# Query products, probability parts and gate biases in another order in an eight-core decoder block

## The chip, the cores and the metric

The kernel runs on the 8 cores of one Trainium2 chip; cores 0 to 3 are die 0 and cores 4 to 7 are die 1. All cores run the same program, each on its own 64 of the 512 tokens, and none sends anything to another. The metric is device time in microseconds of the slowest core, and lower is better.

## The reference

One decoder block, float32, 512 tokens of width 1024:

```
p = x @ W_in                       # h, b, c, q, k, v and two gates
conv  = b * conv3_causal(c * h)
attn  = rmsnorm((softmax(q1 k1) - lam * softmax(q2 k2)) v)      # 8 heads, partial rotary
m = sig(g_conv + gate_b) * (conv @ P_conv) + sig(g_attn + gate_b) * (attn @ P_attn)
x1 = LayerNorm(alpha * x + m @ W_o)
# PEER: per token and head, scores against 2 x 128 sub keys of the queries x1 @ w_pq,
# the 16 best of each, of their 256 sums the 16 best: 16 experts e of 16384
y = sum_e softmax(s)_e * gelu(u_tab[e] . x1) * v_tab[e]
out = LayerNorm(alpha * x1 + y)
```

## The kernel before

Every weight of the block comes as a panel of 128x1024 float32 (512 KB), in one fixed order, through a ring of 24 slots that the SyncE queue (SP) fills, two panels a transfer. A slot is filled again when TensorE has counted up `used` for the panel that lay in it. TensorE works through the panels in program order. Each engine has one instruction stream in program order, so a wait holds up all that stands behind it. PSUM banks of products (`proj`) and of transposes (`turn`) are used in turn, two of each: `wait_free(name)` waits until the bank's former content was read, and `wait_read(name)` until a named content was.

**Keys 6 and 7** (`mixers`). `key(head)` computes all 512 tokens of one key head from high and low float32r parts. VectorE's `rotate_key` (L775) applies the rotary turn: a shuffle out of the bank (L782), a product out of the bank (L783, which sets the bank free), and a product and a sum within SBUF (L788, L793). `turn_probs(pair)` transposes the attention weights of two heads. ScalarE's `probs_high` (L650) writes their rounded part `aT_hi` and VectorE's `probs_low` (L831) the rest, `aT_lo`, which sets the transposes' bank free. `rows_high` (L655) writes the rounded part of a panel of x rows and GpSimd (POOL, L408) the rest. TensorE goes on with `conv_part(0)` (L467): its first products (L478) go into the banks "h" and "c", and "c" is the bank that key 7 was in; its halo products (L488) go into the bank "halo_sums", which the transposed weights of pair 0 were in.

**Biases** (L457). A bias product with K of 4 (L460) opens the bank that `own_block` then adds 16 matmuls of 512 columns to (32 in the trace's rows). The bank "conv_gate" was "h", which ScalarE reads (L700), and "attn_gate" was "c", which VectorE reads for `z_rows` (L878).

**PEER** (`Peer`). Queries and scores are made in four folds of two heads. `queries(fold)` (L1041) makes 256 query columns of 64 tokens from eight panels; panels pq01 serve folds 0 and 1, pq23 serve 2 and 3, and each call counts up `pq_done`. `score(fold)` (L1053) waits for ScalarE's copy of those queries (L1114), transposes them, waits for ScalarE's second copy (L1118) and multiplies with the sub keys (L1065). For folds 1 to 3, ScalarE then copies the scores out (L1122). VectorE's `pick_fold` finds the 16 experts of each token and head. GpSimd (L1033) then issues 128 gathers of 128 rows of 4 KB (512 KB each): per fold 16 of `u_tab`, then 16 of `v_tab`. The gathers go into the same 24 slots. The first 8 wait for the panels of w_o, the next 8 for `pq_done` of 2, and gathers 16 to 23, the first 8 of `v_tab`, for `pq_done` of 4. Later ones wait for the slot's former row to be used: `dotted` counts the dot products of `u_tab` rows on VectorE (L1214), `added` the rows of `v_tab` that TensorE has summed (L1095). At most 8 gathers are in flight.

```
# GpSimd, gather n of 128
if last_panel < FIRST["pq01"]: pool.wait_ge(self.shared.ring.used, last_panel + 1)
else: pool.wait_ge(self.pq_done, 2 if last_panel < FIRST["pq23"] else 4)
```

VectorE's order is pick_fold(0), pick_fold(1), then for each fold `weigh_fold` (16 dot products and the weights for TensorE) and pick_fold(fold + 2). `score(2)` waits until pick_fold(0) has read fold 0's scores, and `score(3)` until ScalarE has copied fold 1's.

Of the kernel before, what the change touches and what calls it, by code (L numbers as in the profile page):

```python
# [39 lines left out]
TT = T // P  # L40
# [14 lines left out]
FOLDS = PK_HEADS // 2  # L55
# [235 lines left out]
class Mixers:  # L291
# [119 lines left out]
    def tensor(self, pe):  # L411
# [45 lines left out]
        def bias(branch, name):  # L457

            pe.wait_ge(self.gate_rows_loaded, 32)
            nc.tensor.matmul(proj.wait_free(pe, name), shared.choose[:, branch], self.gate_rows[:], start=True, stop=False)  # L460
# [47 lines left out]
        def turn_probs(pair):  # L508
            pe.wait_ge(self.diff_ready, pair + 1)
            shared.turn_rows(nc, pe, f"probs{pair}", lambda j: self.a_rows[:, pair % 2, P * j:P * j + P])  # L510
# [25 lines left out]
        conv_part(3)  # L536
        turn_probs(2)
        bias(0, "conv_gate")
        turn_probs(3)
        own_block("conv_gate", own_tokens, biased=True)  # L540
        pe.wait_ge(self.z_ready, 1)
        shared.turn_rows(nc, pe, "z", lambda j: self.z_rows[:, P * j:P * j + P])
        bias(1, "attn_gate")
        own_block("attn_gate", own_tokens, biased=True)

        for pair in range(PAIRS):
# [76 lines left out]
    def scalar(self, act):  # L623
# [31 lines left out]
        def rows_high(n):  # L655

            panel = ring.panel(act, FIRST["x_rows"] + n)
            nc.scalar.activation(self.rows_hi[:, n], panel, ACT.Copy).then_inc(self.rows_hi_taken, 1)  # L658
# [31 lines left out]
        product_out("b", self.b_rows[:], (ring.used, DONE["b"]))  # L690

        act.wait_ge(ring.used, DONE["k7"])
        rows_high(0)
        probs_high(0)
        probs_high(1)
        for n in range(1, TT):
            rows_high(n)
        exponentials(2)
        exponentials(3)
# [31 lines left out]
    def vector(self, dve):  # L731
# [43 lines left out]
        def rotate_key(head):  # L775

            name, bank, slot = f"k{head}", self.key_bank(head), head % KEY_SLOTS
            dve.wait_ge(ring.used, DONE[name])
            if head >= KEY_SLOTS:

                dve.wait_ge(self.scored, (head - KEY_SLOTS) // 2 + 1)
            step(v_.stream_shuffle(self.k_partner[:], bank, [i ^ HALF_ROT if i < ROT_DIM else i for i in range(32)]))  # L782
            rotated = v_.tensor_tensor(self.kT[:, slot], bank, trig[:, 0, 0:T], ALU.mult)  # L783
            if head in (2, 3):
                rotated.then_inc(self.early_read, 1)
            else:
                rotated.then_inc(proj.reading(name), 1)
            step(v_.tensor_tensor(self.k_partner[:], self.k_partner[:], trig[:, 1, 0:T], ALU.mult))  # L788
            if head in (2, 3):
                dve.wait_ge(self.early_read, head - 1)  # L790
            else:
                proj.wait_read(dve, name)
            v_.tensor_tensor(self.kT[:, slot], self.kT[:, slot], self.k_partner[:], ALU.add).then_inc(self.k_ready, 1)  # L793
            dve.wait_ge(self.k_ready, head + 1)
# [70 lines left out]
        dve.wait_ge(self.halo_clear, 1)  # L865
        v_.tensor_copy(self.halo_tile[:, :, 0:HALO], self.halo[:]).then_inc(self.halo_tiled, 1)
        rotate_key(6)
        rotate_key(7)
        probs_low(0)
        probs_low(1)  # L870
        maxima(2)
        maxima(3)
        difference(2)
# [72 lines left out]
class Peer:  # L946
# [90 lines left out]
    def tensor(self, pe):  # L1037
        nc, shared = self.nc, self.shared
        ring, proj, turn, scores = shared.ring, shared.proj, shared.turn, shared.scores

        def queries(fold):  # L1041

            at = 2 * P * (fold % 2)
            out = proj.wait_free(pe, f"pq{fold}")[:, 0:2 * P]
            for half in range(2):
                if fold == 0:

                    pe.wait_ge(*((turn.reading("x1"), TURNS.index("x1") // 2 + 1) if half else (self.x1T_half, 1)))
                last = ring.folded(pe, out, lambda c: self.x1T[:, c, 0], FIRST[("pq01", "pq23")[fold // 2]], release=False,
                                   columns=slice(at, at + 2 * P), chunks=range(DT // 2 * half, DT // 2 * half + DT // 2))  # L1050
            last.then_inc(self.pq_done, 1)

        def score(fold):  # L1053

            proj.wait_read(pe, f"pq{fold}")
            shared.turn_rows(nc, pe, f"pq{fold}", lambda j: self.q_rows[:, fold % 2, P * j:P * j + P], count=2)
            shared.turn.wait_read(pe, f"pq{fold}")

            if fold == 2:
                pe.wait_ge(self.picked, TOPK // GROUP)  # L1060
            elif fold == 3:
                pe.wait_ge(self.s_ready, 1)
            for key in range(2):
                for side in range(2):
                    last = nc.tensor.matmul(  # L1065
                        scores[OWN * side:OWN * side + OWN, 2 + fold % 2, N_KEYS * key:N_KEYS * key + N_KEYS],
                        self.qT[:, fold % 2, key, OWN * side:OWN * side + OWN], self.keys[:, 2 * (2 * fold + key) + side],
                        start=True, stop=True)
            last.then_inc(self.q_scored, 1)

        pe.wait_ge(shared.x1_ready, 1)
        shared.turn_rows(nc, pe, "x1", lambda j: shared.x1[:, P * j:P * j + P])
        queries(0)
        pe.wait_ge(self.keys_loaded, 16)
        score(0)

        pe.wait_ge(self.x1T_copied, 1)
        for c in range(DT):
            last = nc.tensor.transpose(scores[:, c // 4, P * (c % 4):P * (c % 4) + P],
                                       self.x1T[:, c].rearrange("p a n -> p (a n)"), shared.identity[:])  # L1080
        last.then_inc(self.x1_copied, 1)
        for fold in range(1, FOLDS):
            queries(fold)
            score(fold)
        self.norm.repeat(pe, self.norm_rows[:], shared.choose, [proj.wait_free(pe, name) for name in ("ln2_gain", "ln2_shift")])

        pe.wait_ge(self.x1_both_ready, 2)
        for fold in range(FOLDS):
            pe.wait_ge(self.weight_ready, fold + 1)
            for k in range(TOPK):  # L1090
                rows = self.row(pe, fold, 1, k)
                for part in range(2):
                    for half in range(2):
                        first = HALF * half + HALF // 2 * part
                        last = nc.tensor.matmul(self.sums[part][OWN * half:OWN * half + OWN], self.diagonal[:, fold % 2, k],  # L1095
                                                rows[:, first:first + HALF // 2], start=(fold == 0 and k == 0),
                                                stop=(fold == FOLDS - 1 and k == TOPK - 1))
                    if part == 0 and fold == FOLDS - 1 and k == TOPK - 1:
                        last.then_inc(self.first_summed, 1)
                last.then_inc(self.added, 1)  # L1100
        self.norm.exchange(pe, shared.average, shared.turn.wait_free(pe, "moments2")[:, 0:2])
# [274 lines left out]
```

## Time and profile before

| what | value |
| --- | --- |
| time, median of 3 runs | 427.21 us (425.81 to 429.04) |
| the profiled execution's own time | 426.3 us |
| its span, slowest core (core 2) | 424.5 us |
| spans of the cores | 414.5 to 424.5 us |
| TensorE matmul busy | 277.2 us (65%) |
| VectorE busy | 210.3 us (50%) |
| GpSimd busy | 171.6 us (40%) |
| ScalarE busy | 64.9 us (15%) |
| DMA | 128.57 MB, mean 303 GB/s |

A row of the timeline gives start, duration, engine, line and operation, what it writes and reads, how many instructions it stands for, and in brackets how long the engine was idle before it and what ended that. "issue" means that nothing in the profile ended it, "remote" that a semaphore did which the profile ties to no instruction near it. Times are from the start of the core's span.

### The profile page before, as it was taken

To read this page: it belongs to the slowest core of one execution; us is meant where nothing else is said; L and a number is where in the kernel's file an instruction comes from. 1 tells how busy PE (TensorE), PEld (TensorE's weight loads), DVE (VectorE), ACT (ScalarE), POOL (GpSimd) and SP (SyncE) were. 2 spreads that over 40 slices of the span, in tenths; PEclk is the share of its full clock that TensorE was granted. 3 is DMA by queue.
4 is the path that set the end of the run, shared out by engine and by line. 5 is a ranking of instruction groups with operands and counts; after the bars stand their busy time and mean duration, and the time that the engine had idled before them with its cause. 6 is when DMAs were issued, how large, how long until landed. Compare 5 with 4: busy or idle time off the path is not lost.

```text
span 424.5 us, 5104 instructions; the slowest of 8 cores (414.5 to 424.5 us)
## 1 busy us (share of the span) xinstructions
PE 277.2 (65%) x1998; PEld 171.3 (40%) x1998; DVE 210.3 (50%) x480; ACT 64.9 (15%) x108; POOL 171.6 (40%) x149
## 2 busy tenths in 40 slices
PE   7999999699999999987044667005740067400773
PEld 5784838579348875364022333002320033100431
DVE  3898994714210321239489901779228530377203
ACT  4423141402312120111015110001100000000100
POOL 4434040710000000005717765775667675666620
PEclk9999999999999999999558698556995559955698
DMA  7999999979999889995994999999999999999991
GB/s 215 351 330 345 322 341 350 327 280 286 328 345 346 293 289 318 328 345 175 293 320 124 259 319 325 330 321 319 318 331 335 323 321 324 327 330 315 314 308 44
DMA packets 29154, 128.57 MB, mean 303 GB/s; under 512 B 4025, under 2 KB 4669, under 8 KB 22218
## 3 DMA queue, kind: packets, MB, share of 16 engines
q0 software_dynamic: 18592, 67.14, 49.0%
q1 hardware_dynamic: 10240, 60.90, 42.7%
q8 instruction: 16, 0.26, 0.2%
q10 hardware_dynamic: 298, 0.20, 0.1%
q14 instruction: 8, 0.07, 0.1%
HBM read 127.96 MB, written 0.26 MB: 302 GB/s over the span
## 4 chain that ended last, share of the span: by engine, by line
PE 39%; DMA 34%; issue 12%; POOL 8%; DVE 4%; ACT 0%; POOLq 0%; DVEq 0%; SPq 0%
DMA ring<-in_u_tab,expert 17%; DMA ring<-in_v_tab,expert 16%; PE proj L184 12%; POOL ring L1033 8%; PE proj L451 8%; PE scores L555 5%; PE proj L478 3%; PE scores L451 3%; PE turn L488 2%; PE scores L503 2%; PE proj L572 2%; DMA ring<-in_panels 1%; PE turn L281 1%; PE scores L465 1%; DVE kT L793 1%
## 5 line engine op out<-in xcount | busy, mean ns | idle before, releaser
L1095 PE MATMUL scores<-ring,diagonal 128*64 128x256 f32 x512 | 77.3, 436 | 112.1 <-DVE diagonal L1225 91.8
L1033 POOL DMA_INDIRECT ring<-in_u_tab,expert x64 | 66.3, 1036 | 142.2 <-DVE expert L1199 107.3
L1214 DVE SCALAR_TENSOR_TENSOR ring<-ring,x_both 128x1024 f32<-128x1024 f32 x64 | 77.2, 1224 | 76.8 <-DMA ring<-in_u_tab,expert 76.4
L1095 PEld LDWEIGHTS scores<-ring,diagonal 128*64 128x64 f32 x512 | 38.8, 154 | 150.8 <-DVE diagonal L1225 85.9
L1033 POOL DMA_INDIRECT ring<-in_v_tab,expert x64 | 71.5, 1118 | 41.3 <-issue 17.3
L400 POOL TENSOR_TENSOR wk_lo<-ring,wk_hi 128x1024 fp32r<-128x1024 f32 x8 | 20.2, 2527 | 34.5 <-ACT wk_hi L632 34.5
L184 PE MATMUL proj<-ring,own 128*64 128x512 f32 x128 | 28.3, 594 | 0.7 <-issue 0.7
L1141 ACT ACTIVATE weight<-dots 128x16 f32<-128x16 f32 x4 | 0.9, 216 | 135.9 <-DVE ring L1214 135.9
L408 POOL TENSOR_TENSOR rows_lo<-ring,rows_hi 128x1024 fp32r<-128x1024 f32 x4 | 10.4, 2646 | 17.4 <-ACT rows_hi L658 17.4
L184 PEld LDWEIGHTS proj<-ring,own 128*64 128x64 f32 x128 | 9.4, 137 | 18.2 <-issue 18.2
L184 PE MATMUL proj<-ring,x1T 128*64 128x256 f32 x128 | 16.3, 413 | 0.5 <-issue 0.5
L478 PE MATMUL proj<-ring,own 128*64 128x128 f32 x256 | 15.0, 274 | 1.2 <-issue 1.2
L478 PEld LDWEIGHTS proj<-ring,own 128*64 128x64 f32 x256 | 14.2, 137 | 2.6 <-issue 2.6
L281 PE MATMUL turn<-identity,pq_rows 128*128 128x128 f32 x8 | 2.0, 334 | 19.0 <-ACT pq_rows L1114 18.5
L451 PE MATMUL proj<-x_hi,wk_hi 128*128 128x512 f32 x48 | 13.0, 403 | 0.0
L451 PE MATMUL proj<-x_hi,wk_lo 128*128 128x512 f32 x48 | 12.6, 394 | 0.4 <-POOL wk_lo L400 0.4
L451 PE MATMUL proj<-x_lo,wk_hi 128*128 128x512 f32 x48 | 12.5, 392 | 0.4 <-DVE x_lo L763 0.4
L184 PEld LDWEIGHTS proj<-ring,x1T 128*64 128x64 f32 x128 | 10.3, 151 | 5.5 <-issue 2.4
L793 DVE TENSOR_TENSOR kT<-kT,k_partner 128x512 f32<-128x512 f32 x8 | 11.8, 1480 | 0.3
L1240 DVE SCALAR_TENSOR_TENSOR x<-x,scores 128x256 f32<-128x256 f32 x2 | 0.8, 420 | 22.3 <-PE scores L1095 22.2
L899 DVE TENSOR_TENSOR conv<-zT,conv_w 128x512 f32<-128x512 f32 x2 | 1.4, 692 | 20.6 <-ACT zT L717 20.6
L488 PE MATMUL turn<-ring,halo_tile 128*32 128x128 f32 x256 | 9.5, 310 | 2.3 <-DVE aT_lo L834 2.3
(224 smaller groups left out, 405.5 us busy)
## 6 DMA issues: line engine op xcount, KB each, us to landing
ring<-in_panels SPq DMA_DIRECT2D x53, 1024.0 KB, 18.7
ring<-in_panels SPq DMA_DIRECT2D x6, 512.0 KB, 8.5
sub_keys<-in_sub_keys_columns SPq DMA_DIRECT2D x1, 1024.0 KB, 5.9
ring<-in_u_tab,expert POOLq DMA_INDIRECT x64
ring<-in_v_tab,expert POOLq DMA_INDIRECT x64
own<-in_own_columns SPq DMA_DIRECT2D x1, 256.0 KB, 13.4
mask<-in_mask SPq DMA_DIRECT2D x1, 256.0 KB, 25.8
x<-in_own_rows SPq DMA_DIRECT2D x1, 256.0 KB, 18.8
```

Source lines behind the costliest of these rows:

```text
L184: last = self.nc.tensor.matmul(out[OWN * half:OWN * half + OWN], left(c), panel[:, HALF * half + columns.start:HALF * half + columns.stop] ...
L400: self.nc.gpsimd.tensor_tensor(self.wk_lo[:, head % 2], ring.panel(pool, FIRST[f"k{head}"]), self.wk_hi[:, head % 2].bitcast(F32), ALU.sub ...
L408: self.nc.gpsimd.tensor_tensor(self.rows_lo[:, n], ring.panel(pool, FIRST["x_rows"] + n), self.rows_hi[:, n].bitcast(F32), ALU.subtract).t ...
L451: last = nc.tensor.matmul(out, by[:, P * c:P * c + P], x[:, c], start=(at == 0), stop=(at == len(order) - 1))
L478: nc.tensor.matmul(out[OWN * parity:OWN * parity + OWN, at], self.own[:, k], panel[:, P * k:P * k + P], start=(k == 0), stop=(k == DT - 1))
L488: last = nc.tensor.matmul(halo[TILE * tile:TILE * tile + TILE, at], self.halo_tile[:, k], panel[:, P * k:P * k + P], start=(k == 0), stop= ...
L503: last = nc.tensor.matmul(scores[OWN * parity:OWN * parity + OWN, 2 * (pair % 2) + component], self.qT[:, component, j, OWN * half:OWN * h ...
L555: last = nc.tensor.matmul(scores[:, c % 4], rows[:, tile, P * c:P * c + P], probs[:, tile], start=(n == 0), stop=(n == len(passes) - 1))
L793: v_.tensor_tensor(self.kT[:, slot], self.kT[:, slot], self.k_partner[:], ALU.add).then_inc(self.k_ready, 1)
L1033: self.nc.gpsimd.indirect_dma_start(self.shared.ring.rows[:, self.slot(n)], None, self.a[("u_tab", "v_tab")[table]][0], bass.IndirectOffse ...
L1095: last = nc.tensor.matmul(self.sums[part][OWN * half:OWN * half + OWN], self.diagonal[:, fold % 2, k], rows[:, first:first + HALF // 2], s ...
L1214: v_.scalar_tensor_tensor(rows, rows, 1.0, self.x1_both[:], ALU.mult, ALU.mult, accum_out=self.dots[:, fold, k:k + 1]).then_inc(self.dotte ...
```

## The change

Three places change their order; no instruction is added or taken away.

- TensorE: the bias product of the attention gate goes from behind the transposes of z to directly behind that of the convolution gate, ahead of the transposes of pair 3's weights.
- ScalarE and VectorE: the high parts of pairs 0 and 1 go ahead of the first x row panel's, and their low parts ahead of key 7's rotary turn.
- TensorE: `queries(2)` goes ahead of `score(1)` and `queries(3)` ahead of `score(2)`, so that the last query products stand ahead of the third fold's scores.

```
-        turn_probs(3)
-        own_block("conv_gate", own_tokens, biased=True)
         ...
-        bias(1, "attn_gate")          # was behind the transposes of z
+        bias(1, "attn_gate")          # now behind bias(0, "conv_gate")
+        turn_probs(3)
+        own_block("conv_gate", own_tokens, biased=True)

-        rows_high(0)
         probs_high(0)
         probs_high(1)
-        for n in range(1, TT):
+        for n in range(TT):
             rows_high(n)

         rotate_key(6)
-        rotate_key(7)
         probs_low(0)
         probs_low(1)
+        rotate_key(7)

-        for fold in range(1, FOLDS):
-            queries(fold)
-            score(fold)
+        queries(1)
+        queries(2)
+        score(1)
+        queries(3)
+        score(2)
+        score(3)
```

## Rows read from the trace of the kernel before

**Rows 1.** Spans and mean granted TensorE clock: cores 2 and 5, medians of dies
```profile
core 2: 424.5 us, clock 0.847
...
core 5: 419.4 us, clock 0.841
...
die 0 (median of its cores): 423.6 us, clock 0.846
die 1 (median of its cores): 418.5 us, clock 0.849
```

**Rows 2.** The page's DMA share, in tenths, in 40 slices of the span
```profile
DMA  7999999979999889995994999999999999999991
```

**Rows 3.** Timeline of core 2, end of key 7 to the first halo products
```profile
75.28 1.06 ACT L658 ACTIVATE rows_hi<-ring 128x1024 fp32r<-128x1024 f32 x1 [10.21 <-PE proj L451]
...
76.14 0.69 DVE L783 TENSOR_TENSOR kT<-proj,trig 128x512 f32<-128x512 f32 x1
76.25 1.06 ACT L652 ACTIVATE aT_hi<-turn 128x512 fp32r<-128x512 f32 x2
...
76.74 2.63 DVE L788 TENSOR_TENSOR k_partner<-k_partner,trig 128x512 f32<-128x512 f32 x1
...
76.93 3.71 PE L478 MATMUL proj<-ring,own 128*64 128x128 f32 x64 [1.25 <-issue]
...
82.23 1.29 DVE L834 TENSOR_TENSOR aT_lo<-turn,aT_hi 128x512 fp32r<-128x512 f32 x2
...
82.98 3.61 PE L488 MATMUL turn<-ring,halo_tile 128*32 128x128 f32 x64 [2.33 <-DVE aT_lo L834]
```

**Rows 4.** The same halo products on core 0, from its TensorE timeline
```profile
84.59 1.95 PE L488 MATMUL turn<-ring,halo_tile 128*32 128x128 f32 x64 [2.31 <-DVE aT_lo L834]
```

**Rows 5.** Core 2 by stretches: length, busy of five engines, PEclk, DMA share, GB/s
```profile
83.00:85.00 2.00, 2.00 (x40) 1.91 (x44) 0.52 (x1) 0.00 (x0) 2.00 (x2) 0.50 0.89 295
```

**Rows 6.** Timeline of core 2 around the two biases
```profile
107.47 0.69 DVE L878 TENSOR_TENSOR z_rows<-proj,h_rows 128x512 f32<-128x512 f32 x1 [6.96 <-ACT h_rows L636]
...
109.14 0.63 PE L281 MATMUL turn<-identity,a_rows 128*128 128x128 f32 x4 [0.46 <-DVE halo_rows L883]
...
117.31 1.12 PE L460 MATMUL proj<-gate_rows,choose 4*128 4x512 f32 x2
```

**Rows 7.** Timeline of core 2, from the first gather to the first of v_tab
```profile
194.10 1.02 POOL L1033 DMA_INDIRECT ring<-in_u_tab,expert  x1 [107.27 <-DVE expert L1199]
...
196.19 3.62 PE L184 MATMUL proj<-ring,x1T 128*64 128x256 f32 x32
...
196.40 0.39 ACT L1122 ACTIVATE s<-scores 128x256 f32<-128x256 f32 x1 [0.76 <-PE scores L1065]
...
198.59 0.48 DVE L1173 MAX8 best<-s 128x8 f32<-128x128 f32 x2
...
215.56 0.17 DVE L1206 TENSOR_TENSOR below<-top 128x16 f32<-128x16 f32 x1
...
216.91 0.38 ACT L1114 ACTIVATE pq_rows<-proj 128x256 f32<-128x256 f32 x1 [20.13 <-remote]
...
225.08 1.76 POOL L1033 DMA_INDIRECT ring<-in_v_tab,expert  x1 [10.46 <-PE proj L184]
```

**Rows 8.** ScalarE's same copy on core 4
```profile
200.12 0.38 ACT L1114 ACTIVATE pq_rows<-proj 128x256 f32<-128x256 f32 x1 [3.07 <-PE proj L184]
```

**Rows 9.** The first gather of v_tab on core 4
```profile
219.20 1.99 POOL L1033 DMA_INDIRECT ring<-in_v_tab,expert  x1 [0.30 <-issue]
```

**Rows 10.** Two stretches of core 2
```profile
215.00:225.00 10.00, 6.97 (x42) 4.14 (x42) 9.71 (x20) 1.30 (x4) 0.00 (x0) 0.60 0.77 261
225.00:235.00 10.00, 3.00 (x14) 1.28 (x14) 9.89 (x20) 6.15 (x13) 8.66 (x5) 0.74 0.52 159
```

**Rows 11.** The same two stretches of core 4
```profile
215.00:225.00 10.00, 0.00 (x0) 0.00 (x0) 10.00 (x19) 0.00 (x0) 8.78 (x5) 0.50 0.94 313
225.00:235.00 10.00, 5.79 (x36) 3.45 (x38) 9.54 (x43) 1.50 (x2) 7.86 (x8) 0.67 0.90 256
```

## The prediction

> **What bounds the kernel now.** I read the cores' spans first. The slowest core is on die 0, and die 0's median is 5.1 us above die 1's (423.6 against 418.5) at nearly the same clock [rows 1]: something costs only these four cores time. The DMA share by slices comes next [rows 2]: DMA is busy from end to end, with three kinds of holes. They lie at slice 18 (the end of the panels and the first expert choice), at slice 21 (223 to 233 us), and small ones ahead of that. So the kernel has two halves. Until the first gather at 194.1 us [rows 7], TensorE works almost without a pause and never waits for a panel (the waits of TensorE name no DMA from 40 us on); the first half is TensorE's. From there 128 gathers of 512 KB fill the DMA engines until the end, with holes only where GpSimd cannot issue. A microsecond saved on TensorE's path ahead of 194 moves the first gather, and a hole closed behind it moves the end.
>
> The hole of slice 21 is the third reading, the timeline of the choice of experts. On core 2, the third fold's products start at 196.19 and are through by 199.81, yet ScalarE copies them only at 216.91, released by a "remote" event, that is, by the late arrival of `pq_done` of 3 [rows 7]. The other three cores of die 0 show the same row, with 20 to 21 us of idle time ahead of it. All four cores of die 1 copy at once, with 3.07 us of idle time [rows 8]. I cannot say what delays the update on die 0. But its consequence is written out in program order: TensorE stands in `score(2)`, which needs that copy, and `queries(3)` is queued behind it. So `pq_done` reaches 4 only at about 225, and GpSimd, done with the `u_tab` rows at 214.6, idles 10.46 us before the first `v_tab` gather, released by TensorE's products [rows 7]. On core 4 the same gather follows its predecessor after 0.30 us [rows 9]. What it costs in transfers: from 215 to 235 us core 2's DMA engines were busy 0.77 and 0.52 of two stretches of 10 us, so 2.3 + 4.8 = 7.1 us were lost [rows 10]; on core 4 it was 0.6 + 1.0 = 1.6 us [rows 11]. The difference, 5.5 us, is about what separates the dies.
>
> **The change, part by part.**
>
> *Query products.* No instruction is added. `queries(2)` needs the bank of fold 0, long read, and panels that no wait of before names; `queries(3)` needs the bank of fold 1, read by ScalarE's copy just after `queries(1)`, before the trouble begins. So `queries(3)` ends at about 203 us (199.5 + 3.6) and waits for nothing that die 0 delays in the trace. Neither GpSimd nor SP is moved. Two bounds for die 0. If the last update arrives at once, GpSimd goes on at 214.9 and the idle 10.46 us shrink to 0.3. If TensorE's update is held back as that of the third fold was (17.1 us, to 216.9), and the rest of the products is only then done, it is some 219.4 us: 5.7 us of 10.46 are saved. Even then most of the hole closes, since 8 gathers in flight are still moving; in the trace the DMA share falls only some 8 us after GpSimd stops. I take 1.6 us as the remaining loss, core 4's, and so 5.5 us gained on die 0; the worse bound leaves about 3 us, so 4 gained. On die 1 nothing waits here, and its gain is nothing.
>
> What the move delays is fold 1's score: its transposes stand behind 32 more products, 3.3 to 3.6 us. ScalarE's score copy ends at 196.8 and VectorE takes it up at 198.59 [rows 7], so 1.8 us of that is slack and pick_fold(1) starts about 1.6 us later. Behind it on VectorE are the dot products and weights of fold 0. Their first consumers are gather 24, issued eight gathers after the first of `v_tab`, and gather 40; both have several us in hand. Nothing.
>
> *Probability parts.* Before, the wait of 2.33 us ahead of the halo products is for `aT_lo` of pair 0, which VectorE makes after all of key 7's turn [rows 3]. After: ScalarE makes `aT_hi` of pair 0 from 75.28 to 75.88 and of pair 1 by 76.4 (two in 1.06 us); VectorE makes both low parts in 1.29 us, so by 77.2. Key 7's shuffle and first product, 1.5 us before (key 7's end at 75.3 to 76.83), are then done at 78.7 instead of 76.83, and that sets free the bank which `conv_part(0)` needs: it starts at 78.75 instead of 76.93, 1.82 us later. The 2.33 us are gone. Net 0.5 us earlier on TensorE, one wait exchanged for another, longer by less. The last steps of key 7 and `rows_lo` on GpSimd end 1 to 2 us later; their readers, score(3) and conv_part(2), stand behind two whole convolution parts.
>
> One row gives a worse bound. Key 7's second product (L788, two inputs in SBUF) took 2.63 us beside GpSimd's subtractions, against 0.69 for the first (L783, one input in a PSUM bank), which ran mostly before GpSimd started [rows 3]. In the new order L783 lies wholly beside GpSimd. If it is stretched like L788, the bank comes 1.9 us later and the part loses 1.4 us instead of gaining 0.5. I take 0.5, since L783's last 0.4 us already lay beside GpSimd without a stretch. The Trainium skill (SBUF — State Buffer, Who interferes with whom) says that a VectorE instruction with two SBUF inputs contends with a GpSimd instruction that reads SBUF and one with at most one does not; by that rule the part gains 0.5, by plain contention of both engines it would lose 1.4, and the rows so far bear the rule out.
>
> The clock goes into this part too. Core 2 went to the half level (1.2 GHz, granted 0.50) after the 2.33 us pause [rows 5], and its halo products took 3.61 us [rows 3]; on core 0, after the same pause, 1.95 [rows 4]. Three of eight cores show the fall. In the new order there is one pause of 3.07 us instead of 1.25 and 2.33. Cores that now fall and did not before lose 1.7 us; a core that is spared gains it. I put 0.3 us of loss on it, with 1.7 either way as bounds.
>
> *Biases.* The second bias product needs the bank that VectorE's `z_rows` has read by 108.16, and the first bias product occupies TensorE until 108.7 [rows 6]: no new wait. It then covers the idle 0.46 us in front of the transposes of pair 3, which before waited for VectorE, and delays them and the convolution gate by 0.6 us; its 1.05 us behind z disappear (1.12 with overlap). Net 0.45 us. The transposes of z are 0.6 us later, and SP's small loads that wait for them likewise; the panels behind are issued well ahead.
>
> *Sum.* First half: 0.5 + 0.45 - 0.3 = 0.65 us earlier on all cores. Die 0: 5.5 us more. Core 2: 424.5 - 6.1 = 418.4. Core 5, the slowest of die 1: 419.4 - 0.65 = 418.75 [rows 1]; it has nothing to gain from the closed hole and now sets the end. Span gain 5.75 us at most; I take 5.2, since the greatest of eight close cores lies a little above each single forecast. The profiled execution: 426.3 (1.8 around its span) - 5.2 = 421.1. The median of the runs lies 0.9 above it: 427.2 - 5.2 = 422.0 us.
>
> **Rivals.**
>
> *Late updates still stop GpSimd.* The disturbance of die 0 is not lifted, only its victim changed: VectorE's own steps are slow there too (pick_fold(1) takes from 198.59 to 215.7, 17.1 us [rows 7]). If `pq_done` of 4 comes after 221, or the gathers stop again a little later, half of the hole stays. For: the update that was late was of the same engine and semaphore. Against: the products no longer wait for a second engine. 0.65 + 2 to 3: 424.3 us.
>
> *Nothing to measure.* The hole closes but the unprofiled runs have another slowest core, or the gathers of die 0 and the first half lose elsewhere what they gain: 425.5 to 427.5, taken at 426.5.
>
> *Slower.* Fold 1's scores now follow 32 products, so their update may be the one that is late on die 0. If it arrives at 217, pick_fold(1) runs to 234 at the pace of the trace. Gather 24 needs the first dot product. GpSimd reaches it at about 227 to 229, so the move decides for worse once the first dot product is later than that: at 235 GpSimd stops for 6 to 8 us, then goes at VectorE's pace, and the rows of `v_tab` are released only behind all 16 dot products and the weights. With the 1.4 us of key 7, that is 10 us of hole for 7.1: 427.2 + 3 + 1 = 431 us. For: an update of 3.3 us earlier would be hit alike. Against: in the trace of before the scores of fold 1, made at 196, were not hit, and up to 8 gathers in flight hide part of a stop.
>
> **How the numbers follow.** Forecast (hole closed) 0.56, half closed 0.21, nothing 0.11, slower 0.12. A measurement of this kernel can tell about 1% from no change (422.9 to 431.5 is "within"). Of the forecast's 0.56, 0.46 lies under 422.9, with 0.04 of the half-closed case: faster 0.50. Slower by over 1% takes half of the last case: 0.06; within 1%: 0.44. The forecast's own range is 419.5 to 424 (1.7 us of clock, 1.4 us of key 7, 1.5 us of the late update). The range for 8 in 10 reaches on through the half-closed case and most of the unchanged one: 419.5 to 427.5.
>
> **What the changed profile would show.** Query products: on die 0 the first `v_tab` gather within 5 us of the last of `u_tab`, and DMA share above 0.85 from 215 to 235; the dies' medians within 2 us. Probability parts: no wait for `aT_lo` ahead of the halo products, and a pause near 3.1 us ahead of the first convolution products. Biases: two bias products in a row, no 0.46 us pause. I am wrong if the dies stay apart though GpSimd does not stop, if GpSimd stops for another release, or if L783 takes over 2 us.

## The result, and the profile after

The changed kernel took 422.62 us (median of 7 runs; the five that count here took 422.24 to 423.26). The kernel before, measured beside it, took 425.81 to 429.04 us in the four of its runs that count. The ratio is 0.990, with a 95% interval of 0.988 to 0.993: on the 427.2 us of the forecast a gain of 4.2 us, where 5.2 were forecast. In part of the executions a pair of cores runs at a lower granted clock and some 15 to 25 us longer; such runs, and such cores, are left out of every comparison here, and where fewer than eight cores are counted below, the others were such cores.

The profiled execution took 423.26 us, its span 421.4 us. The spans of the cores and the page's DMA share (of core 4, now the slowest; slices of 10.5 us):

```profile
core 2: 418.9 us, clock 0.843
core 3: 412.5 us, clock 0.853
core 4: 421.4 us, clock 0.826
...
die 0 (median of its cores): 414.5 us, clock 0.842
die 1 (median of its cores): 419.8 us, clock 0.835
```

```profile
DMA  6999999959899968995699999999999999999991
```

Against [rows 1], die 0 went from 423.6 to 414.5 us and die 1 from 418.5 to 419.8. The order of the dies is turned round, and here the end is set on die 1, by a core that has nothing to gain from a closed hole. Core 4 is behind because its first gather is late: 200.9 us, where the other cores have 192.8 to 198.7. Over the five runs the dies are closer: die 0's cores take 416.1 us in the mean and die 1's 418.8; the slowest core was on die 1 three times and core 0 twice.

**GpSimd's stop.** The `v_tab` gather that came 10.46 us after its predecessor [rows 7] comes 1.95 us after it. First core 2's GpSimd timeline, then ScalarE's, whose copies of queries (L1116), of their transposes (L1120) and of scores (L1124) are the L1114, L1118 and L1122 of before:

```profile
214.06 0.94 POOL L1032 DMA_INDIRECT ring<-in_u_tab,expert  x1 [0.91 <-issue]
216.32 0.95 POOL L1032 DMA_INDIRECT ring<-in_u_tab,expert  x1 [1.31 <-issue]
219.22 0.94 POOL L1032 DMA_INDIRECT ring<-in_v_tab,expert  x1 [1.95 <-remote]
220.46 0.94 POOL L1032 DMA_INDIRECT ring<-in_v_tab,expert  x1 [0.31 <-issue]
```

```profile
196.14 0.38 ACT L1116 ACTIVATE pq_rows<-proj 128x256 f32<-128x256 f32 x1 [2.53 <-PE proj L184]
201.72 0.38 ACT L1120 ACTIVATE pqT<-turn 128x256 f32<-128x256 f32 x1 [5.20 <-remote]
204.60 0.38 ACT L1124 ACTIVATE s<-scores 128x256 f32<-128x256 f32 x1 [2.50 <-PE scores L1064]
204.88 0.38 ACT L1116 ACTIVATE pq_rows<-proj 128x256 f32<-128x256 f32 x1
219.02 0.38 ACT L1120 ACTIVATE pqT<-turn 128x256 f32<-128x256 f32 x1 [13.76 <-remote]
```

The late update is still there: ScalarE idles 13.76 us ahead of the third fold's `pqT`, "remote" again. TensorE waits behind it, but what stands in its queue there is `score(2)`, and the last query products are through. TensorE's timeline shows them at 203.01, and the wait after them:

```profile
203.01 4.93 PE L184 MATMUL proj<-ring,x1T 128*64 128x256 f32 x32
207.88 0.44 PE L281 MATMUL turn<-identity,pq_rows 128*128 128x128 f32 x2
219.46 1.12 PE L1064 MATMUL scores<-sub_keys,pqT 128*64 128x128 f32 x8 [11.14 <-ACT pqT L1120]
```

GpSimd is released at 219.2 all the same, some 11 us after the products ended at 207.9: the update of `pq_done` itself arrives late now. The stop is 1.85, 2.82, 1.95 and 4.85 us on cores 0 to 3 and 0.27 to 0.31 on die 1. (On cores 1 and 3 ScalarE's lateness comes in two parts instead, 8.9 to 9.0 us ahead of the second fold's `pqT` and 9.1 to 12.8 ahead of a copy of scores.) By stretches, core 2's DMA share in the two windows of [rows 10] rose from 0.77 and 0.52 to 1.01 and 0.96 (columns as there):

```profile
215.00:225.00 10.00, 4.31 (x20) 2.56 (x21) 7.99 (x24) 1.81 (x5) 5.33 (x6) 0.50 1.01 326
225.00:235.00 10.00, 2.33 (x3) 0.33 (x1) 10.00 (x19) 4.27 (x8) 8.78 (x5) 0.50 0.96 322
```

**Key 7 and the probability parts.** Core 1's timeline, a core at full clock here; it answers to [rows 3]:

```profile
76.20 1.08 ACT L652 ACTIVATE aT_hi<-turn 128x512 fp32r<-128x512 f32 x2 [10.20 <-PE proj L451]
76.90 1.29 DVE L833 TENSOR_TENSOR aT_lo<-turn,aT_hi 128x512 fp32r<-128x512 f32 x2 [3.81 <-ACT aT_hi L652]
...
78.11 0.73 DVE L781 STREAM_SHUFFLE k_partner<-proj 128x512 f32<-128x512 f32 x1
78.31 10.43 POOL L408 TENSOR_TENSOR rows_lo<-ring,rows_hi 128x1024 fp32r<-128x1024 f32 x4 [18.39 <-ACT rows_hi L658]
78.88 0.69 DVE L782 TENSOR_TENSOR kT<-proj,trig 128x512 f32<-128x512 f32 x1
79.49 1.78 DVE L787 TENSOR_TENSOR k_partner<-k_partner,trig 128x512 f32<-128x512 f32 x1
...
79.67 3.71 PE L478 MATMUL proj<-ring,own 128*64 128x128 f32 x64 [3.07 <-issue]
...
83.32 1.96 PE L488 MATMUL turn<-ring,halo_tile 128*32 128x128 f32 x64
```

One pause of 3.07 us on all eight cores, no wait ahead of the halo products, and the product out of the bank (L782) takes 0.69 us beside GpSimd, unstretched: each as forecast.

**Biases.** TensorE's timeline of core 1 shows what was not forecast:

```profile
106.10 1.95 PE L460 MATMUL proj<-gate_rows,choose 4*128 4x512 f32 x4 [0.22 <-ACT h_rows L636]
107.98 0.65 PE L281 MATMUL turn<-identity,a_rows 128*128 128x128 f32 x4
108.56 8.78 PE L184 MATMUL proj<-ring,own 128*64 128x512 f32 x32
```

The convolution gate's 32 matmuls take 8.78 us; on core 0 of the same execution they take 7.09, and on all cores of the execution before 7.09 to 7.24. The stretches of core 4 (PEclk is the third number from the right) show why:

```profile
112.00:114.00 2.00, 2.00 (x6) 0.75 (x7) 1.71 (x3) 0.97 (x2) 0.00 (x0) 1.00 1.07 320
114.00:116.00 2.00, 2.00 (x8) 0.73 (x8) 0.85 (x3) 1.44 (x2) 0.00 (x0) 0.56 0.99 332
116.00:120.00 4.00, 4.00 (x18) 1.24 (x16) 0.00 (x0) 0.44 (x1) 0.00 (x0) 0.79 0.93 283
```

The grant falls to the half level (0.50, 1.2 GHz) at 114.2, just when the gate's matmuls begin, and costs 1.7 us. Four of eight cores show such a fall between 109 and 115 us; in the profile of the kernel before none did. Three of these four fall again at 181 to 186 us, and lose 1.5 us more between the output products and the first queries.

### The profile page after: what moved, and what is told of

It is laid out like the page before. It is cut to its first block, busy times and chain, and to the rows that moved or that the text cites. A ratio compares the mean times of both kernels' runs of the same rounds, so it can differ in the third digit from the quotient of the medians.

```text
span 421.4 us, 5104 instructions; the slowest of 8 cores (410.6 to 421.4 us)
## 1 busy us (share of the span) xinstructions
PE 283.9 (67%) x1998; PEld 173.9 (41%) x1998; DVE 208.8 (50%) x480; ACT 64.8 (15%) x108; POOL 172.1 (41%) x149
## 4 chain that ended last, share of the span: by engine, by line
PE 43%; DMA 39%; issue 10%; POOL 5%; DVE 2%; ACT 0%; POOLq 0%; DVEq 0%
DMA ring<-in_u_tab,expert 19%; DMA ring<-in_v_tab,expert 18%; PE proj L184 13%; PE proj L451 9%; PE scores L555 5%; POOL ring L1032 5%; PE proj L478 4%; PE scores L451 3%; PE turn L488 2%; DMA ring<-in_panels 2%; PE scores L503 2%; PE proj L572 2%; PE turn L281 1%; PE scores L465 1%; POOL wk_lo L400 1%
## 5 line engine op out<-in xcount | busy, mean ns | idle before, releaser
L1097 PE MATMUL scores<-ring,diagonal 128*64 128x256 f32 x512 | 78.9, 455 | 119.1 <-DVE diagonal L1227 96.0
L1032 POOL DMA_INDIRECT ring<-in_u_tab,expert x64 | 68.2, 1065 | 143.7 <-DVE expert L1201 107.8
L1216 DVE SCALAR_TENSOR_TENSOR ring<-ring,x_both 128x1024 f32<-128x1024 f32 x64 | 77.1, 1223 | 73.4 <-DMA ring<-in_u_tab,expert 72.7
L1032 POOL DMA_INDIRECT ring<-in_v_tab,expert x64 | 70.2, 1096 | 29.6 <-issue 19.5
L184 PE MATMUL proj<-ring,own 128*64 128x512 f32 x128 | 29.9, 621 | 0.0
L478 PE MATMUL proj<-ring,own 128*64 128x128 f32 x256 | 16.2, 288 | 3.1 <-issue 3.1
L184 PE MATMUL proj<-ring,x1T 128*64 128x256 f32 x128 | 14.4, 381 | 0.5 <-issue 0.5
L451 PE MATMUL proj<-x_hi,wk_lo 128*128 128x512 f32 x48 | 13.9, 425 | 0.5 <-POOL wk_lo L400 0.5
L451 PE MATMUL proj<-x_lo,wk_hi 128*128 128x512 f32 x48 | 13.8, 422 | 0.0
L451 PEld LDWEIGHTS proj<-x_hi,wk_hi 128*128 128x128 f32 x48 | 9.3, 202 | 7.4 <-issue 5.6
L632 ACT ACTIVATE wk_hi<-ring 128x1024 fp32r<-128x1024 f32 x8 | 8.5, 1058 | 17.1 <-PE proj L451 9.2
```

The lines of the kernel that those rows point to most:

```text
L184: last = self.nc.tensor.matmul(out[OWN * half:OWN * half + OWN], left(c), panel[:, HALF * half + columns.start:HALF * half + columns.stop] ...
L451: last = nc.tensor.matmul(out, by[:, P * c:P * c + P], x[:, c], start=(at == 0), stop=(at == len(order) - 1))
L478: nc.tensor.matmul(out[OWN * parity:OWN * parity + OWN, at], self.own[:, k], panel[:, P * k:P * k + P], start=(k == 0), stop=(k == DT - 1))
L632: nc.scalar.activation(self.wk_hi[:, head % 2], panel, ACT.Copy).then_inc(self.wk_hi_taken, 1)
L1032: self.nc.gpsimd.indirect_dma_start(self.shared.ring.rows[:, self.slot(n)], None, self.a[("u_tab", "v_tab")[table]][0], bass.IndirectOffse ...
L1216: v_.scalar_tensor_tensor(rows, rows, 1.0, self.x1_both[:], ALU.mult, ALU.mult, accum_out=self.dots[:, fold, k:k + 1]).then_inc(self.dotte ...
```

## The experiments

I tell the runs apart by four readings of the profiled execution: the way from pair 1's transposes to the next part's convolution products (**turn**), from the first bias product to the first output product (L555, **gates**), the stop of GpSimd on die 0 (**stop**), and the number of cores whose clock falls at 108 to 116 us and at 177 to 187 us (**falls**). Beside them stand the mean spans of the cores of die 0 and die 1 over all runs, less those of the kernel before on the same chip. Taken as independent cores, their standard error is some 0.5 to 1.1 us, largest in e7 to e11, so a difference of one microsecond in a single row says little, and the same sign in several rows says something.

```
                              turn   gates  stop   falls     die 0  die 1  ratio, 95% interval
before                        9.57   17.81  10.80  0, 0 of 8   -      -    1
the change                    9.39   17.93   2.86  4, 3 of 8   -      -    0.990 (0.988-0.993)
e1 queries only               9.39   17.81   3.54  0, 0 of 8  -6.2   +0.1  0.992 (0.987-0.996)
e2 without queries            9.77   18.77  10.33  8, 7 of 8  +1.6   +1.3  1.005 (1.001-1.009)
e3 biases only                9.75   18.42   8.88  3, 3 of 4   -      -    one profile
e4 queries(3) held            9.40   18.47  26.30  5, 4 of 6   -      -    no ratio
e5 probability parts only     9.38   18.38  10.95  2, 4 of 6  +0.1   +0.7  1.000 (0.995-1.005)
e6 without biases             9.78   18.00   3.00  1, 5 of 8  -5.9   +0.8  0.992 (0.986-0.999)
e7 bank of key 7 first        6.77   17.79   2.80  0, 1 of 6  -8.7   -3.1  0.986 (0.982-0.990)
e8 biases parted              9.34   19.88   3.23  8, 4 of 8  -2.9   +3.1  no ratio
e9 the change again           9.90   18.33   3.35  6, 3 of 8  -5.0   +1.2  no ratio
e10 e7 with the biases        6.77   17.51   3.42  1, 2 of 4  -8.8   -1.5  no ratio
e11 only queries(3) moved     9.31   18.07   5.91  1, 0 of 6  -5.6   +0.2  no ratio
e12 four gathers in flight    9.38   18.01   0.37  1, 0 of 8   -      -    one profile
```

Kernels e1 to e4, e5 to e8 and e9 to e12 ran on one chip each. "No ratio" means that too few whole runs of either kernel could be compared; the columns of the dies stand even so, since they count single cores.

The falls at 108 to 116 us, by the place of the second bias: with both biases ahead of the gate's matmuls and behind each other (the change twice, e2, e3, e4, e10) 27 of 38 cores fell, with the transposes between them (e8) 8 of 8, and with the second bias in its old place (before, e1, e5, e6, e7, e11, e12) 5 of 50.

**e1, the query products alone.** The edit is the third place of the diff, on the kernel before.

> The kernel before with only the query products moved. Theory 1, the gain is GpSimd's closed stop on die 0: the stop between gathers 15 and 16 falls on cores 0 to 3 from about 10.8 us to under 5, their time from the first gather to the end falls from 228 to about 220 us, die 1 stays at 222, and the ratio is that of the whole change, 0.990 (0.987 to 0.993). Rival, the gain is TensorE's in the first half (probability parts and biases): the ratio is 1.00 and the first gather no earlier. Rival, half and half: 0.995.

Measured: 0.992. On core 2 the stop is 3.07 us:

```profile
215.37 0.95 POOL L1033 DMA_INDIRECT ring<-in_v_tab,expert  x1 [3.07 <-remote]
```

Die 0 gains 6.2 us, die 1 nothing (+0.1). The first half is as before, so this part by itself brings what the whole change brings.

**e2, the change without the query products.** The first two places of the diff.

> The whole change without the query products: probability parts and biases only. Theory 1: the stop of 10 to 11 us on die 0 is back and the ratio is 1.000 (0.998 to 1.002), since the first half gained nothing in the trace of the changed kernel (first gather at 195.95 us in the mean of the cores, 195.45 before). The prediction's own working (0.5 and 0.45 us saved, 0.3 lost to the clock) gives 0.9985. If the two places cost more in clock than they save, 1.002 or above.

Measured: 1.005, slower, on both dies alike. The stop on core 2 stays:

```profile
226.94 1.96 POOL L1032 DMA_INDIRECT ring<-in_v_tab,expert  x1 [11.44 <-PE proj L184]
```

All eight cores fall to the half level at 109 to 115 us and seven of them again later. On core 2 the gate's 32 matmuls take 8.78 us, as on core 1 above. So the two first-half parts together lose 1.3 to 1.6 us, where I had them gain 0.65.

**e3, the biases alone.**

```
         bias(0, "conv_gate")
+        bias(1, "attn_gate")
         turn_probs(3)
         ...
-        bias(1, "attn_gate")
```

> The kernel before with only the two bias products together. Theory: the stretch from the first bias product to the first product with the probabilities is 17.09 us on cores whose clock stays up, against 17.79 before, and on some cores (four of eight in the changed kernel, none of eight before) the granted clock falls to 0.50 there and the stretch takes 18.7 to 18.8. Rival, the falls came from the shift that the probability parts made: then no core falls here and all eight show 17.1. Die 0 keeps its stop of 10 to 11 us.

Four cores of this one profile count. Three of them fall at 111 to 113 us and again later (60.1 us from the output products to the queries instead of 58.6); the fourth does neither and keeps the 0.7 us. The old order showed no such fall on the 16 cores of the kernel before and of e1. Die 0's stop was expected at 10 to 11 us; on the two cores that count it is 5.7 and 12.1.

**e4, the stop made longer.** `queries(3)` waits for 12 dot products of fold 0:

```
         score(1)
+        pe.wait_ge(self.dotted, 12)
         queries(3)
```

> The changed kernel in which TensorE waits for the twelfth dot product of fold 0 ahead of the last query products, so that GpSimd has to stop on both dies. Theory 1 (a stop of GpSimd behind gather 15 costs the time): die 1 now shows a stop of 7 to 10 us and its time from the first gather to the end grows from 221.5 to 226 to 229 us, as die 0 had before; the slowest core is at 426 to 430 us. Rival, the stop is hidden by the gathers in flight and die 0 gained by something else: die 1 stays near 222 us.

On cores 4 and 5 of die 1 the stop is 11.0 and 15.0 us, longer than the 7 to 10 expected, and the way from the first gather to the end 232.6 and 231.7 us, where the change has 221.5 on the mean. Core 4:

```profile
236.26 0.94 POOL L1032 DMA_INDIRECT ring<-in_v_tab,expert  x1 [11.05 <-PE proj L184]
```

On die 0 the stop is 24 to 29 us (mean 26.3) and the way 239 to 247 (243.0), against 2.9 and 220.2. So a microsecond of stop costs 0.8 us at the end on die 1 and 1.0 on die 0. The wait also holds up the last two folds' scores; but GpSimd stops nowhere else for more than 3.3 us (before gather 113, as in other kernels here), so those scores were not what it waited for. In the forecast I had let the eight gathers in flight hide some of the stop.

**e5, the probability parts alone.** The second place of the diff.

> The probability parts alone. Theory: the pause ahead of the first convolution products is 3.07 us and the next part's products start 8.60 us behind the turn of pair 1 on cores at full clock (0.55 us earlier than the 9.15 of the kernel before) and 10.0 to 10.3 us on the four to six cores that fall to the half level at 79 to 85 us; so the first half gains nothing on the mean. The stretch from the first bias product to the output products stays at 17.79 us with no fall at 109 to 115 us, and die 0's stop of GpSimd stays at 9.7 to 11.4 us. Ratio 0.997 to 1.003, most likely 1.000. Rival: the falls at 109 to 115 us come from the changed pause here and not from the biases; then some cores show them here, with 18.7 to 18.8 us for that stretch, and the ratio is 1.003 to 1.006.

Measured: 1.000, interval 0.995 to 1.005. The pause is 3.07 us, the next products 8.60 us behind the turn at full clock, and three of six cores fall near 81 us. But two of six cores also fall at 110 to 112 us, and four later, with both biases in their old places. The rival had something: a fall here needs no pair of biases, though with the pair it is more frequent (27 of 38 cores against 5 of 50).

**e6, without the biases, and e7, key 7's bank first.** e6 is the change with the second bias back in its place. e7 is e6 with key 7's turn split: its shuffle and the product that sets the bank free stand ahead of the low parts, and the rest behind:

```
-        probs_low(0)
-        probs_low(1)
-        rotate_key(7)
+        rotate_key(7, between=lambda: (probs_low(0), probs_low(1)))
         # rotate_key calls between() behind the product out of the bank
```

> Query products and probability parts, biases in their old places. Theory (the bias pair costs more than it gives): stretch from first bias to output products 17.79 us on all cores, no clock fall at 109 to 115 or 180 to 187 us, die 0's stop 2 to 5 us. It is as fast as the query products alone or better: 0.988 to 0.992. Against the whole change (17.09 us on half the cores, 18.78 and later 60.1 instead of 58.6 us on the other half) each core gains 0.5 us on the mean and the slowest up to 2.5 us: 0.988, the whole change beside it at 0.990. Rival (the biases' 0.7 us is a net gain and the falls are chance): this kernel is 0.5 us or more slower than the whole change: 0.992 or above.

> As the kernel without the biases, but of key 7's turn the shuffle and the product that read its bank stand ahead of the two low parts, and the other two steps behind them. Theory: the bank for the first convolution products comes as before, pause 1.25 us; the low parts end 1.5 us after that, long before the halo products, so the pause of 2.33 us is gone as well. The halo products start 5.0 us behind the turn of pair 1 (7.3 before, 6.7 in the change) and the next part's products 6.8 us (9.15 and 8.60): 1.8 us gained against the whole change's order on every core at full clock. Clock falls at 79 to 88 us on at most two of eight cores, since no pause above 1.3 us is left. Ratio 0.984 to 0.988. Rival (the pause is needed elsewhere: the panels, x rows' parts or the next bank end later and take the gain back): the halo products start 5 us behind but the next part's products over 8 us behind, ratio 0.989 to 0.992.

e6 measured 0.992 with an interval of 0.986 to 0.999, where the theory had 0.988 and the rival 0.992 or above: the ratio does not tell them apart. Each taken against the kernel before on its own chip, it stands 0.9 and 0.4 us better than the change (e9: -5.0 and +1.2): the sign of my theory, within the error. One core fell at 111 us and five at 179 to 186, where I had expected none at either place.

e7 measured 0.986, the best kernel here, as expected. Core 0:

```profile
77.84 0.73 DVE L781 STREAM_SHUFFLE k_partner<-proj 128x512 f32<-128x512 f32 x1
78.61 0.69 DVE L782 TENSOR_TENSOR kT<-proj,trig 128x512 f32<-128x512 f32 x1
...
79.21 1.28 DVE L835 TENSOR_TENSOR aT_lo<-turn,aT_hi 128x512 fp32r<-128x512 f32 x2
...
79.40 3.71 PE L478 MATMUL proj<-ring,own 128*64 128x128 f32 x64 [1.24 <-issue]
...
83.04 1.96 PE L488 MATMUL turn<-ring,halo_tile 128*32 128x128 f32 x64
```

The pause is back at 1.24 us and the 2.33 us of [rows 3] are gone too. None of six cores falls near 80 us, none at 110, one at 178. Both dies gain 2.8 and 3.9 us over e6. Of these, 1.8 us are the shorter way (8.60 to 6.77 us at full clock) and 1.2 the falls near 80 us (turn: 9.78 to 6.77 us on the mean).

**e8, the biases parted.** On e1, the second bias stands behind pair 3's transposes:

```
         turn_probs(3)
+        bias(1, "attn_gate")
         own_block("conv_gate", own_tokens, biased=True)
```

> Query products, and the second bias behind the transposes of pair 3 instead of directly behind the first; probability parts as before. Theory (two neighbouring bias products bring the clock fall): first bias, a pause of about 0.46 us, transposes, second bias, own block. No time is filled, so the stretch is 17.1 to 17.8 us, with no fall at 109 to 115 us on any core; ratio 0.990 to 0.992. Rival (any order in which both biases and the transposes stand in one stretch ahead of the gate's matmuls brings it): falls at 109 to 115 us on four or more cores, stretch 18.7 to 19 us there and 60.1 instead of 58.56 us behind; ratio 0.993 to 0.997.

My theory failed. The clock falls on all eight cores, though the 0.46 us pause stands between the two biases. Core 3:

```profile
111.01 1.09 PE L460 MATMUL proj<-gate_rows,choose 4*128 4x512 f32 x2 [0.22 <-ACT h_rows L636]
112.56 0.63 PE L281 MATMUL turn<-identity,a_rows 128*128 128x128 f32 x4 [0.46 <-DVE halo_rows L883]
113.12 1.12 PE L460 MATMUL proj<-gate_rows,choose 4*128 4x512 f32 x2
114.17 6.21 PE L184 MATMUL proj<-ring,own 128*64 128x512 f32 x20
```

The gates take 19.4 us or more, and both dies lose some 3 us against e1. It is not the neighbourhood of the two biases. What the orders with many falls have in common is that both biases and the transposes stand in one stretch ahead of the gate's matmuls. That this is the cause is the reading that is left; no run varied the length of that stretch.

**e9, the change again, and e10, e7 with the biases.**

> The whole change, on the same chip and beside the three kernels that follow. Theory: 0.989 to 0.992 as measured before; the second bias brings a clock fall at 109 to 115 us on about half the cores or more (stretch from first bias to output products 18.7 us there, 17.09 elsewhere), the stop of GpSimd on die 0 is 2 to 5 us.

> The whole change with key 7's bank read ahead of the low parts (pause 1.25 us, halo products 4.9 us behind the turn, as measured without the biases). Theory (the pair of biases costs as much as it gives or more, since it brings clock falls at 109 to 116 us): 0.986 to 0.989, no better than the same kernel with the biases in their old places (0.986), and better than the whole change by 0.4 to 1 us (1.8 us on full-clock cores). Rival (the cores that fall at 109 to 116 us are those that had a 3.07 us pause at 77): without that pause no core falls there, the stretch is 17.09 us everywhere, and the kernel is 0.984 to 0.986, the best.

e9 shows six falls at 108 to 113 us and three later. Die 0 gains 5.0 us and die 1 loses 1.2. e10 gains 8.8 and 1.5 us, and its one run in which all cores count took 418.1 us. One of its four cores fell at 109 us, where the rival had none. Of the orders with both biases ahead it has the fewest falls, but on four cores only: whether the short pause at 77 us is why is not shown. Against e7 (-8.7, -3.1) it is no better.

**e11, only `queries(3)` moved.**

```
         queries(1)
         score(1)
         queries(2)
         queries(3)
         score(2)
         score(3)
```

> On the kernel before, only the fourth group of query products goes ahead of the third fold's scores; the third group stays behind fold 1's. Theory: what counts is that the fourth update of pq_done no longer stands behind ScalarE's late copy; so the stop on die 0 is 2 to 5 us as with the whole move, and the ratio is 0.990 to 0.993. Rival: on die 0 updates that come after about 199 us are late whatever they wait for; here the fourth comes as in the change, so only the third's place differs, and a larger stop (over 6 us) would show that the place of the third matters: 0.994 to 0.998.

The stop is 3.65 and 8.16 us on cores 0 and 1 (4.1 and 6.5 on the other two); die 0 gains 5.6 us. So the fourth group's place does most of it. The third's may do some, as the stop over 6 us that the rival asked for came on two of four cores: in this order the 64 products run into a time in which TensorE itself is slow on die 0. Core 1:

```profile
195.68 4.70 PE L184 MATMUL proj<-ring,x1T 128*64 128x256 f32 x41
200.93 0.41 PE L184 MATMUL proj<-ring,x1T 128*64 128x256 f32 x1 [0.55 <-issue]
...
209.01 0.58 PE L184 MATMUL proj<-ring,x1T 128*64 128x256 f32 x1 [1.60 <-issue]
211.92 0.58 PE L184 MATMUL proj<-ring,x1T 128*64 128x256 f32 x1 [2.33 <-issue]
214.84 0.58 PE L184 MATMUL proj<-ring,x1T 128*64 128x256 f32 x1 [2.34 <-issue]
```

**e12, four gathers in flight** (`IN_FLIGHT = 4` on the kernel before).

> The kernel before with at most 4 gathers in flight instead of 8. Theory (the late updates of die 0 come with the mass of the gathers' packets): the third update of pq_done reaches ScalarE earlier than the 17.1 us of delay, the stop of GpSimd shrinks from 10 to 11.5 us to under 6, while the gathers themselves may be issued later. Rival (the delay has nothing to do with how many gathers are in flight): the same delay of 15 to 20 us and a stop of 10 us or more.

The third fold's copy on core 2 follows at 200.00 instead of 216.91 [rows 7]. ScalarE idles 3.39 to 6.34 us ahead of it on the four cores of die 0, against 3.07 on core 4 where nothing was late [rows 8]. And the stop is 0.3 to 0.5 us on all eight cores:

```profile
195.02 0.39 ACT L1122 ACTIVATE s<-scores 128x256 f32<-128x256 f32 x1 [0.76 <-PE scores L1065]
200.00 0.39 ACT L1114 ACTIVATE pq_rows<-proj 128x256 f32<-128x256 f32 x1 [4.59 <-remote]
```

With half the gathers in flight the delay on die 0 is gone but for 0.3 to 3.3 us. The kernel is slower all the same: from the first gather to the end it takes 234 to 250 us instead of 221 to 230, and the dies' medians are 437 and 438 us.

## Why the prediction was right, and where it was not

The time (422.0 forecast, 422.62 measured) and the side are right; the profiled execution, forecast at 421.1, took 423.26. One sign was missed: the dies' medians were to lie within 2 us, and they lie 5.3 apart, die 0 now ahead (2.7 in the mean over the five runs). By steps:

- **The stop of GpSimd is what separates the dies: shown.** e1 shortens it to 3.5 us and gains 6.2 us on die 0 alone; e2 and e5 leave it and gain nothing there; e4 opens it on die 1, which then takes some 11 us longer from the first gather to the end.
- **The query term, 5.5 us on die 0, was sized somewhat low.** Die 0's gain less die 1's is 6.3 us in e1, 6.7 in e6, 5.6 in e7, 6.0 in e8, 6.2 in e9, 7.3 in e10 and 5.8 in e11, 6.3 in the mean, each with an error of about a microsecond. I had costed the stop by the DMA share lost in two windows, 7.1 us less core 4's 1.6. By e4, counting the stop itself at 0.8 to 1 us each gives 6.3 to 7.9 us for the 7.9 us less of it: the lower end is nearer than 5.5, the upper end is too high.
- **The second bound for the stop came true, its time partly by luck.** `pq_done` of 4 was late itself, and GpSimd went on at 219.2 on core 2 where I had worked out 219.4. I had let the products wait until 216.9 and end behind that; they ended at 207.9, and only the update came some 11 us later, so the agreement of the two times is chance. It cost less than the bound allowed for, as the DMA share of 1.01 and 0.96 shows. The rival of late updates had the mechanism right and the price wrong: half of the hole did not stay.
- **Fold 1's scores: the size was off, the end not.** I had pick_fold(1) start 1.6 us later; on core 2 it starts at 205.0 instead of 198.6 [rows 7], since ScalarE's `pqT` is released late (5.20 us, "remote"). The first dot product starts at 220.8, well ahead of gather 24, which GpSimd issues at 235.7; the rival of a slower kernel needed a first dot product behind the time at which GpSimd reaches that gather, and did not come about. Its late update did come, on cores 1 and 3, where fold 1's scores are copied at 212.7 and 215.6 (it had assumed 217). What it had wrong is the pace: pick_fold(1) then took 9 us and not 17, and the first dot product starts at 221.9 and 224.9, gather 24 at 227.9 and 228.3. So the time in hand was not always several us; in e1 core 1 started its first dot product at 231.0 and issued gather 24 at 233.6.
- **Probability parts: the order of the steps right, the sum wrong.** The pause of 3.07 us, the missing wait and the unstretched L782 are as forecast, and at full clock the way is 8.60 us instead of 9.15 (0.55). The Trainium skill (SBUF — State Buffer, Who interferes with whom) says that a VectorE instruction with at most one SBUF input does not contend with GpSimd; by that rule, the trace agrees, L782 keeps its 0.69 us. What I priced too low is the clock: the fall at 79 to 89 us came on 14 of 42 cores with the old pauses (before, e1, e3, e8, e11, e12) and on 28 of 44 with the 3.07 us pause (the change twice, e2, e4, e5, e6). It also cost more: 0.5 to 1.7 us of the turn with the old pauses, 0.8 in the mean, and 1.3 to 1.7 with the new one (2.8 once), 1.6 in the mean. Together that is some 0.7 us a core, where I had put 0.3. Alone the part is worth nothing (1.000).
- **Biases: the step that failed is the 0.45 us, a gain with "no new wait".** There was none, and the stretch did shrink at full clock, by 0.70 us and not 0.45. But the move puts a stretch of small work (four products with K of 4 and four transposes) ahead of the gate's matmuls, and the clock falls on 4 and 6 of 8 cores in the change, 8 of 8 in e2, 3 of 4 in e3 and 5 of 6 in e4 (5 of 50 with the old order), at 1.7 us each, with 1.5 us more on most of them at 180 to 187 us. The sum had no term for this: I had looked for clock falls at the pause and not at the biases. Net cost by the pairs that differ in nothing else: 0.9 and 0.4 us (e9 against e6), -0.1 and 1.6 (e10 against e7), by dies, each within its error. That the move gains nothing is shown; how much it costs is not.
- **The sum.** The first half costs die 1, where nothing else changed, about a microsecond (+0.8 in e6, which has the probability parts alone, +1.3 in e2 and +1.2 in e9 with both), where 0.65 us were forecast as gain on all cores. Where die 1 sets the end, this would account for the microsecond between 5.2 and 4.2 us. That die 1 would set the end was forecast and held in three of five runs; the core was another one.

**Open.** What makes a given core fall: the same instructions in the same order fell on core 1 and not on core 0 of one execution, and the later falls at 179 to 187 us also came without the earlier ones (e5, e6). No run here changed the stretch at 181 us. And what exactly delays updates on die 0 is not shown beyond its dependence on the gathers in flight. A late fetch of instructions does not fit: in the kernel before, no instruction packet moved on core 2 between 192.7 and 218.0 us, and the late copy went on at 216.91.

## What to carry to other kernels

Ask of each wait on a long list of producers what else is queued ahead of the producer on its engine; work whose inputs are ready belongs ahead of work that waits for another engine, above all when a count of it feeds the DMA queues. Before filling a short pause with small products, look at the granted clock around it on every core: 0.7 us gained there was paid back with 1.7 us on 27 of 38 cores. And where a step both frees a bank and goes on working, split it, so that the bank comes first (e7: 1.4% off the kernel before, against 1.0% for the change).

## What the runs showed of the hardware

- While eight gathers were in flight, the cores of die 0, and in the rows read here only those, saw late semaphore updates (8.9 to 21 us of "remote" idle time), VectorE steps with gaps of 1.4 to 2.7 us in the choice of experts (core 2 of the change), and in e11 TensorE matmuls of 0.4 to 0.6 us issued up to 2.9 us apart, waiting for nothing that the profile shows. With four in flight (e12) the update was 0.3 to 3.3 us late.
- The clock fell to the half level behind stretches in which TensorE was not idle for more than 0.22 us at a time (core 4 of the change, 109 to 114 us) or 0.46 us (e8), so no longer pause is needed for it; what stood there were products with K of 4 and transposes.
- A gather's issue on GpSimd took 0.94 us, and 1.98 to 2.00 us while VectorE ran its dot products (L1216, 1.22 us each; core 2 of the change, 224 to 240 us; neither is shown to cause the other).
